# A decoder pair on one core: the norm's factor is applied to the results of two layers instead of to their inputs

## The chip, the cores and the metric

The kernel runs on one core of one Trainium2 chip. The metric is the time of one execution on the device, in microseconds (us). Three executions were timed, and one more was profiled.

## The reference, cut to what matters

Two transformer blocks run on 512 tokens of width 1024. Each block adds the results of its layers to a running sum `x`, and each layer reads a normed copy of that sum. Two layers matter here: the feed-forward layer at the end of block 1, whose first product has 4096 columns, and the memory attention of block 2, whose queries have 1024 columns.

```
def rms_norm(x, w):
    x32 = x.astype(f32)
    y = x32 * lax.rsqrt(jnp.mean(x32 * x32, axis=-1, keepdims=True) + EPS)
    return (y * w.astype(f32)).astype(x.dtype)

# end of block 1 (what the kernel computes)
h = rms_norm(x, norm2_w)
x = x + square(relu(h @ ffn_w1)) @ ffn_w2

# memory attention of block 2
n = rms_norm(h, norm_mem)
q = (n @ w_mem_q).reshape(B, S, MEM_HEADS, MEM_HEAD_DIM)
```

The norm has two parts: a gain for each column (`w`) and one factor for each token (the reciprocal root of the mean square).

## The kernel before, in words

**Layout.** Activations are kept turned, with columns on the 128 partitions and the 512 tokens along the free side. The running sum `res` is eight tiles of 128x512, `xt(0)` to `xt(7)`. A result tile of a layer is 128 output columns by 512 tokens in one PSUM bank. A layer with 32 such tiles is `up0` to `up31` (first feed-forward product), one with eight is `wo0` to `wo7` (output projection of block 1's mixers), `mx0` to `mx7` (the same of block 2) or `memq0` to `memq7` (memory queries). `down` (tiles `dn`) is the second feed-forward product.

**Three matmuls for one.** Weights and activations are fp32, and each is split into a rounded high part and a low rest, both of type fp32r. A tile is made by `features` (line 1730) with 8 steps k of three matmuls: high x high, low activation x high weight, high activation x low weight.

**Weights.** SP loads 1 MB of weights into one of three slots of `ring`; a slot holds two parts, one per tile. ScalarE (ACT) rounds a part to `w_high` (`round_weights`, line 596) and GpSimd (POOL) makes the rest `w_low` (`split_weights`, line 613). There are two buffers, so a part is rounded when the tile two before it is filled. The call `ahead(name)` on ACT's queue does this: at tile m it rounds the part of tile m + 2.

**Order.** Each engine has a program written out by hand, with semaphores between them: `filled` waits for a tile's last matmul, `taken` for the instruction that has read a bank. Tiles `up` turn over four banks, so `up4` needs the bank of `up0`.

**The norm between two layers** (lines 749 to 826). VectorE (DVE) adds each of the eight finished tiles to `res` (`add_to_residual`, line 2489). ACT squares each of them into `sq` (`big_square`, 755), POOL sums the squares into `acc` (`big_sum`, 773 and 776), TensorE (PE) adds over the partitions by a product with ones (`big_total`, 783), and ACT turns this into the factor `rb` by Ln and Exp (`big_factor`, 789 and 791). Then, for each k, DVE multiplies `xt(k)` by gain and factor into a buffer (`big_apply`, 814; four buffers in `prob` and `prob_t`), ACT rounds it to `act_high` (`big_round`, 824) and DVE makes `act_low` (811). The first tile of the next layer follows k by k.

**Eviction.** For `up`, ACT does relu from the bank and then the square (2219, 2220). For `memq`, ACT copies (2069).

**Beside it.** While PE is in `up`, DVE computes the angles and the sine inputs for block 2's rotary embedding (lines 2502 to 2516, 27 instructions). They need the positions and a table of constants, which POOL loads (1666, 1668) behind the split of `up3` on its queue. At `up16` ACT computes the sines.

Of the kernel before, what the change touches and what calls it, by code (L numbers as in the profile page):

```python
# [28 lines left out]
ALU = mybir.AluOpType  # L29
# [8 lines left out]
S = 512  # L38
# [93 lines left out]
def two_blocks(nc, A, out):  # L132
# [3 lines left out]
    with ctx:  # L136
# [3 lines left out]
        def sem(name):  # L140
            return ctx.enter_context(nc.semaphore(name))
# [59 lines left out]
        def ar(i, n=1):  # L201
            return arena[:, i * S:(i + n) * S]
# [32 lines left out]
        big_ss = sem("big_ss")  # L235
        big_rb = sem("big_rb")
        big_out = sem("big_out")
        nrm_sq = sem("nrm_sq")
        nrm_ss = sem("nrm_ss")
        nrm_rb = sem("nrm_rb")  # L240
# [202 lines left out]
        use_banks(0, 1, 2, 3)  # L443
        for m in range(8):
            plan(f"wo{m}", "dve")
        UP0 = len(tiles)
        for m in range(32):
            plan(f"up{m}", "act", f"up{m // 2}", m % 2 == 1)
        DOWN0 = len(tiles)
        def plan_down(name):  # L450

# [52 lines left out]
        for m in range(8):  # L504
            plan(f"mx{m}", "dve")
        for m in range(8):
            plan(f"memq{m}", "act", f"mem_q{m // 2}", m % 2 == 1)
        for m in range(8):
            plan(f"memo{m}", "dve")
        for i in range(11):  # L510
# [267 lines left out]
        def big_total(eng, name):  # L778

            b = big_at[name]  # L780
            w = bigs[b][3]
            eng.wait_ge(big_add, 8 * b + 8)
            nc.tensor.matmul(bank[BIG_BANK][:, 0:w], ones, acc[:, 0:w], start=True, stop=True).then_inc(big_ss, 1)
# [33 lines left out]
                    rest(k - 1)  # L817
            rest(7)

        def big_round(eng, name):  # L820

            for k in range(8):
# [42 lines left out]
        def in_parts(eng, name):  # L865
            eng.wait_ge(part_out, split_src_at[name] + 1)

        def round_hidden(eng, name, parts, n, before, up):

            filled(eng, f"{up}{n - 1}")  # L870
            for k in range(n):
                if k >= 8:
                    eng.wait_ge(hidden_used, before + k - 7)
                taken(eng, f"{up}{k}")
# [824 lines left out]
        def _(eng):  # L1699
# [253 lines left out]
                norm_sums(eng, f"y{g}")  # L1953
            for m in range(8):
                features(f"wo{m}", parts="y" if m == 0 else None)
            big_total(eng, "ffn1")
            for m in range(32):
                features(f"up{m}", big="ffn1" if m == 0 else None)
            down("dn", "h", "wd", 32)
            big_total(eng, "mix")  # L1960
            for h in range(4):
# [72 lines left out]
            big_total(eng, "mem")  # L2034
            for m in range(8):
                features(f"memq{m}", big="mem" if m == 0 else None)
            taken(eng, "memq7")
            eng.wait_ge(mem_back, 32)
            attend_pe(eng, N_GQA, N_ALL)
# [20 lines left out]
        def _(eng):  # L2060
# [142 lines left out]
                if name in split_big_at:  # L2203
                    big_round(eng, name)

            big_norm("ffn1", "wo", keep_ahead=True)
# [15 lines left out]
            round_hidden(eng, "h", "wd", 32, 0, "up")  # L2222
# [84 lines left out]
            big_norm("mem", "mx", keep_ahead=True)  # L2307
            for m in range(8):
                take(f"memq{m}", ar(MEMQ + m))
                ahead(eng, f"memq{m}")  # L2310

            def pair_end_mem(eng, u):
# [37 lines left out]
        def _(eng):  # L2350
# [140 lines left out]
            for k in range(KT):  # L2491
                add_to_residual(f"wo{k}", k)
            big_apply(eng, "ffn1")
# [5 lines left out]
            eng.wait_ge(pos_in, 16)  # L2499
            eng.wait_ge(const2_in, 16)  # L2500
            dve = nc.vector
            link(eng, "dve", dve.tensor_copy(angle, pos_i.bitcast(I32)))
            link(eng, "dve", dve.tensor_scalar(angle, angle, const("rate"), None, ALU.mult))
            link(eng, "dve", dve.tensor_scalar(whole_i.bitcast(I32), angle, 1 / TURN, None, ALU.mult))
            link(eng, "dve", dve.tensor_copy(fold, whole_i.bitcast(I32)))
            for c in (C1, C2, C3):
                link(eng, "dve", dve.scalar_tensor_tensor(angle, fold, -c, angle, ALU.mult, ALU.add))
            for i, t in enumerate((sin16, cos16)):
                link(eng, "dve", dve.tensor_scalar(t, angle, math.pi / 2 * i, None, ALU.add))
                for _ in range(2):  # L2510
                    link(eng, "dve", dve.tensor_scalar(fold, t, math.pi, -TURN, ALU.is_gt, ALU.mult))
                    link(eng, "dve", dve.tensor_tensor(t, t, fold, ALU.add))
                    link(eng, "dve", dve.tensor_scalar(fold, t, -math.pi, TURN, ALU.is_lt, ALU.mult))
                    link(eng, "dve", dve.tensor_tensor(t, t, fold, ALU.add))
                pi = float(np.nextafter(np.float32(math.pi), np.float32(0)))
                dve.tensor_scalar(t, t, pi, -pi, ALU.min, ALU.max).then_inc(trig_dve, 1)
# [4 lines left out]
            link(eng, "dve", dve.tensor_tensor(mx, lb[:, :, 0, :], lb[:, :, 1, :], ALU.max))  # L2521
            dve.tensor_tensor(e[:, :, 0, :], lb[:, :, 0, :], mx, ALU.subtract)
            dve.tensor_tensor(e[:, :, 1, :], lb[:, :, 1, :], mx, ALU.subtract).then_inc(low_dve, 1)
            eng.wait_ge(low_act, 1)
            link(eng, "dve", dve.tensor_tensor(mx, e[:, :, 0, :], e[:, :, 1, :], ALU.add))
            link(eng, "dve", dve.reciprocal(low_max, low_max))
            link(eng, "dve", dve.tensor_tensor(low.rearrange("p (d h) -> p d h", h=4), mx, e[:, :, 0, :], ALU.mult))
            link(eng, "dve", dve.tensor_scalar(one_low, low, -1.0, 1.0, ALU.mult, ALU.add))
            link(eng, "dve", dve.tensor_scalar(nsink, sink_sb[:, :], -1.0, None, ALU.mult))
            for k in range(32):  # L2530
                part_rest(eng, f"h{k}")
            for k in range(KT):
# [87 lines left out]
                if m:  # L2620
                    part_rest(eng, f"g{m - 1}")
            part_rest(eng, "g7")
            for k in range(8):
                add_to_residual(f"mx{k}", k)
            big_apply(eng, "mem")

            def rests_of_head(eng, u):

# [66 lines left out]
```

## Time and profile before

| | |
|---|---|
| three timed executions | 2073.63, 2080.94 and 2081.39 us, median 2080.94 |
| the profiled execution | 2080.77 us, with a span of 2078.9 us on the core |
| busy share of the span | PE 91%, PE weight loads 69%, DVE 40%, ACT 35%, POOL 33% |
| mean granted TensorE clock | 0.936 of full speed |
| the chain that ended last | PE 73%, issue 11%, POOL 6%, DVE 5%, ACT 4% |

The span runs from the first to the last instruction; the execution's own time is 1.9 us longer. PE is busy nearly always, so an average says little about where it waits. In the lists, a line is: start in us, length in us, engine, line, operation, output <- inputs; in brackets the idle time of the engine before it, and what ended that.

### The profile page before, as it was taken

Reading aid. Unit: us, or ns where it says so; the run is one execution under the profiler, and the core shown is the slowest. Engines: PE = TensorE matmul, PEld = TensorE weight load, DVE = VectorE, ACT = ScalarE, POOL = GpSimd, SP = SyncE. Lnnn points to the kernel's source line nnn. Section 1 sums busy time; section 2 is a strip of 40 time slices with the busy share of each in tenths; the row PEclk is TensorE's granted clock in tenths of the full one; section 3 lists DMA queues with packets and bytes.
Section 4 is the critical chain, followed back from the end, with each engine's and each line's share of the span. In section 5 each row is a group of like instructions: output and inputs, shape, how many; then the busy total and the mean of one; then the engine's idle time right before and its main releaser. Section 6 shows DMA issues by size and latency. Waiting matters only on the chain.

```text
span 2078.9 us, 21428 instructions
## 1 busy us (share of the span) xinstructions
PE 1901.0 (91%) x8370; PEld 1440.6 (69%) x8370; DVE 831.7 (40%) x1416; ACT 734.7 (35%) x1328; POOL 693.4 (33%) x376
## 2 busy tenths in 40 slices
PE   5998789998889998997989989997989989999996
PEld 3786455664568887885866667775668768887784
DVE  2302233454424003444145567775323244354443
ACT  4122132336533433223344344444233333223322
POOL 3332100001144443445322245552242434444343
PEclk9989658998999999998999999999989999999997
DMA  4422211111024232222211111111321123222221
GB/s 154 106 75 70 63 41 41 61 61 61 16 65 129 87 96 87 96 102 81 71 61 46 57 31 51 47 37 60 122 80 63 48 75 101 89 94 102 81 81 41
DMA packets 122197, 152.27 MB, mean 73 GB/s; under 512 B 8779, under 2 KB 110561, under 8 KB 121458
## 3 DMA queue, kind: packets, MB, share of 16 engines
q1 hardware_dynamic: 118016, 136.80, 20.6%
q0 software_dynamic: 2384, 11.76, 1.5%
q10 hardware_dynamic: 1698, 2.35, 0.3%
q8 instruction: 67, 1.10, 0.2%
q14 instruction: 32, 0.26, 0.0%
HBM read 144.90 MB, written 6.00 MB: 73 GB/s over the span
## 4 chain that ended last, share of the span: by engine, by line
PE 73%; issue 11%; POOL 6%; DVE 5%; ACT 4%; ACTq 1%; DMA 0%; POOLq 0%; DVEq 0%
PE bank L1730 35%; PE bank L1787 13%; POOL w_low L613 4%; PE bank L1103 3%; POOL acc L776 2%; PE bank L1936 2%; PE bank L1487 2%; PE bank L1745 2%; PE bank L1054 2%; PE bank L1939 2%; PE bank L965 2%; PE bank L2030 1%; PE bank L1888 1%; PE bank L973 1%; PE bank L696 1%
## 5 line engine op out<-in xcount | busy, mean ns | idle before, releaser
L613 POOL TENSOR_TENSOR w_low<-ring,w_high 128x1024 fp32r<-128x1024 f32 x224 | 541.8, 2420 | 972.8 <-ACT w_high L596 972.7
L1730 PE MATMUL bank<-act_high,w_high 128*128 128x512 f32 x1328 | 541.0, 407 | 26.8 <-DVE act_low L811 23.9
L1730 PE MATMUL bank<-act_low,w_high 128*128 128x512 f32 x1328 | 523.8, 394 | 0.0
L1730 PE MATMUL bank<-act_high,w_low 128*128 128x512 f32 x1328 | 523.7, 394 | 0.0
L596 ACT ACTIVATE w_high<-ring 128x1024 fp32r<-128x1024 f32 x224 | 235.4, 1053 | 373.8 <-PE bank L1787 202.7
L1730 PEld LDWEIGHTS bank<-act_high,w_high 128*128 128x128 f32 x1328 | 253.1, 191 | 105.1 <-issue 39.4
L1730 PEld LDWEIGHTS bank<-act_high,w_low 128*128 128x128 f32 x1328 | 252.8, 190 | 54.9
L1730 PEld LDWEIGHTS bank<-act_low,w_high 128*128 128x128 f32 x1328 | 254.0, 191 | 49.2 <-issue 2.2
L863 DVE TENSOR_TENSOR act_low<-arena,act_high 128x512 fp32r<-128x512 f32 x73 | 133.2, 1842 | 234.3 <-ACT act_high L857 234.3
L1787 PE MATMUL bank<-act_high,w_high 128*128 128x512 f32 x432 | 172.5, 399 | 17.3 <-DVE act_low L863 9.8
L1787 PE MATMUL bank<-act_low,w_high 128*128 128x512 f32 x432 | 171.7, 397 | 0.0
L1787 PE MATMUL bank<-act_high,w_low 128*128 128x512 f32 x432 | 171.3, 396 | 0.0
L1787 PEld LDWEIGHTS bank<-act_high,w_high 128*128 128x128 f32 x432 | 83.5, 193 | 36.4 <-issue 18.8
L2069 ACT ACTIVATE arena<-bank 128x512 f32<-128x512 f32 (+3 forms) x51 | 30.0, 589 | 201.7 <-PE bank L1730 168.9
L1787 PEld LDWEIGHTS bank<-act_low,w_high 128*128 128x128 f32 x432 | 83.4, 193 | 17.6
L1787 PEld LDWEIGHTS bank<-act_high,w_low 128*128 128x128 f32 x432 | 83.3, 193 | 17.5
L2489 DVE TENSOR_TENSOR res<-res,bank 128x512 f32<-128x512 f32 x40 | 27.5, 688 | 146.4 <-PE bank L1730 107.6
L1103 PE MATMUL bank<-prob_t,arena 128*64 128x128 f32 (+1 forms) x432 | 69.4, 289 | 0.0
L718 DVE SCALAR_TENSOR_TENSOR arena<-arena,col_sb,rb 128x512 f32<-128x512 f32 (+3 forms) x31 | 24.2, 796 | 95.9 <-ACT rb L710 95.8
L2652 DVE SCALAR_TENSOR_TENSOR arena<-arena,col_sb 128x512 f32<-128x512 f32 x22 | 60.8, 2765 | 0.8
L1072 ACT ACTIVATE prob_t<-bank 128x256 f32<-128x256 f32 (+4 forms) x56 | 22.3, 398 | 108.0 <-PE bank L1054 108.0
L1103 PEld LDWEIGHTS bank<-prob_t,arena 128*64 128x64 f32 (+1 forms) x432 | 45.5, 138 | 16.6 <-issue 14.4
(316 smaller groups left out, 2434.1 us busy)
## 6 DMA issues: line engine op xcount, KB each, us to landing
ring<-in_ffn_w SPq DMA_DIRECT2D x32, 1024.0 KB, 5.4
ring<-in_w_in SPq DMA_DIRECT2D x28, 1024.0 KB, 5.3
ring<-in_w_up SPq DMA_DIRECT2D x22, 1024.0 KB, 5.1
ring<-in_w_down SPq DMA_DIRECT2D x11, 1024.0 KB, 5.0
ring<-in_w_mem_kv SPq DMA_DIRECT2D x8, 1024.0 KB, 5.3
ring<-in_cmp_w SPq DMA_DIRECT2D x4, 1024.0 KB, 5.5
ring<-in_w_out SPq DMA_DIRECT2D x4, 1024.0 KB, 5.4
ring<-in_w_mix_out SPq DMA_DIRECT2D x4, 1024.0 KB, 5.2
```

The lines of the kernel that those rows point to most:

```text
L596: nc.scalar.activation(part(w_high, name), raw_part(name), ACT.Copy).then_inc(w_rounded, 1)
L613: nc.gpsimd.tensor_tensor(part(w_low, name), raw_part(name), part(w_high, name).bitcast(F32), ALU.subtract).then_inc(w_split, 1)
L776: nc.gpsimd.tensor_tensor(acc[:, 0:w], acc[:, 0:w], s_k, ALU.add).then_inc(big_add, 1)
L863: nc.vector.tensor_tensor(low, src, high.bitcast(F32), ALU.subtract).then_inc(part_out, 1)
L965: last = nc.tensor.matmul(b[:, 0:w], ar(AQ + h // 2)[r, qs], keys, start=True, stop=kind != "cmp")
L1054: last = nc.tensor.transpose(b[0:w, i * P:(i + 1) * P], p[:, i * P:i * P + w], ident)
L1103: last = nc.tensor.matmul(o, v, prob_t[0:r, (u % 2) * S + i * P:(u % 2) * S + (i + 1) * P], start=i == 0 and kind not in ("slc", "win"), s ...
L1487: last = nc.tensor.matmul(bank[at % 2][:, cs], keys[:, cs], qs[:, cs], start=True, stop=True)
L1730: last = nc.tensor.matmul(b[0:rows, :], w[:, k, 0:rows], a, start=k == 0 and n == 0, stop=k == KT - 1 and n == 2)
L1745: last = nc.tensor.matmul(b[:, t * cols:(t + 1) * cols], a[:, t * P:(t + 1) * P], w[:, k, c0:c0 + cols], start=k == 0 and n == 0, stop=k = ...
L1787: ins = nc.tensor.matmul(banks[m][:, :], w_, a, start=k == 0 and p == 0, stop=k == n - 1 and p == 2)
L2652: dve.scalar_tensor_tensor(c, g[:, 2:S + 2], w[2], c, ALU.mult, ALU.add).then_inc(conv2_out, 1)
```

## The change

The gain is still multiplied onto the activations, but the token's factor is not. It is multiplied onto the results when DVE evicts them. Since the factor is positive, relu(a) times the factor is relu of a times the factor.

- DVE multiplies only the gain, with `big_gain`, four of them already between the additions. It makes the rests with `big_low`.
- ACT rounds the first two parts, squares the last tile, rounds the other six, and then makes the factor (`big_norm_behind`).
- PE computes `up0` (or `memq0`) before the sum over partitions.
- DVE evicts all 32 tiles `up` and all 8 `memq`. For `up`, ACT only squares, and it does so behind the weights of the tile after next and a wait for DVE.
- DVE's angle block `trig` stands behind the eviction of `up1`; two short blocks stand behind `up12` and `up20`.

```
 PE   for m in range(8):
          features(f"wo{m}", parts="y" if m == 0 else None)
-     big_total(eng, "ffn1")
      for m in range(32):
          features(f"up{m}", big="ffn1" if m == 0 else None)
+         if m == 0:
+             big_total(eng, "ffn1")

 ACT
+     def big_norm_behind(name, tile_name):
+         for k in range(KT):
+             ahead(eng, f"{tile_name}{k}")
+             if k == KT - 1:
+                 filled(eng, f"{tile_name}{k}")
+                 big_round(eng, name, (0, 1))
+             taken(eng, f"{tile_name}{k}")
+             big_square(eng, name, k)
+         big_round(eng, name, range(2, KT))
+         big_factor(eng, name)
...
-         b = filled(eng, f"up{m}")
-         link(eng, "act", nc.scalar.activation(ar(m), b[:, :], ACT.Relu))
-         nc.scalar.activation(ar(m), ar(m), ACT.Square).then_inc(taken_act, 1)
+         filled(eng, f"up{m}")
          ahead(eng, f"up{m}")
+         taken(eng, f"up{m}")
+         nc.scalar.activation(ar(m), ar(m), ACT.Square).then_inc(up_sq, 1)
...
 DVE
+     def add_and_scale(name, tile_name):
+         for k in range(KT):
+             add_to_residual(f"{tile_name}{k}", k)
+             if k < 4:
+                 taken(eng, f"{tile_name}{k}")
+                 big_gain(eng, name, k)
+         taken(eng, f"{tile_name}7")
+         for k in range(KT):
+             big_low(eng, name, k)
+             if 1 <= k < KT - 3:
+                 eng.wait_ge(big_out, 8 * big_at[name] + k)
+                 big_gain(eng, name, k + 3)
...
+     for m in range(32):
+         b = filled(eng, f"up{m}")
+         eng.wait_ge(big_rb, big_at["ffn1"] + 1)
+         dve.scalar_tensor_tensor(ar(m), b[:, :], 0.0, rb[:, 0:S], ALU.max, ALU.mult).then_inc(taken_dve, 1)
+         if m == 1:
+             trig()
...
+     add_and_scale("mem", "mx")
+     for m in range(8):
+         b = filled(eng, f"memq{m}")
+         eng.wait_ge(big_rb, big_at["mem"] + 1)
+         dve.tensor_tensor(ar(MEMQ + m), b[:, :], rb[:, 0:S], ALU.mult).then_inc(taken_dve, 1)
```

How the instructions stand now is shown for two engines. On DVE, at the step from `wo` to `up`, the order before was this (`act_low` is the rest of an activation, `strips` holds the angles, L814 is the product with gain and factor):

```order
L2489 TENSOR_TENSOR res<-res,bank 128x512 x8
L814 SCALAR_TENSOR_TENSOR prob<-res,col_sb,rb 128x512 x2
L811 TENSOR_TENSOR act_low<-prob,act_high 128x512
L814 SCALAR_TENSOR_TENSOR prob_t<-res,col_sb,rb 128x512
...
L811 TENSOR_TENSOR act_low<-prob_t,act_high 128x512 x2
L2502 CAST strips<-strips 128x512
L2503 TENSOR_SCALAR strips<-strips,const_sb 128x512
```

On DVE at the same place, with the change:

```order
L825 TENSOR_SCALAR prob_t<-res,col_sb 128x512
L2519 TENSOR_TENSOR res<-res,bank 128x512 x4
L831 TENSOR_TENSOR act_low<-prob,act_high 128x512 x2
L825 TENSOR_SCALAR prob<-res,col_sb 128x512
...
L831 TENSOR_TENSOR act_low<-prob_t,act_high 128x512 x2
L2584 SCALAR_TENSOR_TENSOR arena<-bank,rb 128x512 x2
L2550 CAST strips<-strips 128x512
L2551 TENSOR_SCALAR strips<-strips,const_sb 128x512
```

The rests no longer stand behind the factor `rb`. Two evictions (L2584) stand ahead of the first instruction on the positions (L2550), and the other 30 behind the last one.

On ACT, from the last squares of `wo` on, the order with the change is this (L598 rounds a weight part, L837 an activation, L2251 is the square of an `up` tile):

```order
L598 ACTIVATE w_high<-ring 128x1024
L837 ACTIVATE act_high<-prob 128x512 x2
L757 ACTIVATE sq<-res 128x512
L837 ACTIVATE act_high<-prob_t 128x512 x2
...
L791 ACTIVATE rb<-bank,eps_t 128x512
L793 ACTIVATE rb<-rb 128x512
L598 ACTIVATE w_high<-ring 128x1024
L2251 ACTIVATE arena<-arena 128x512
```

The rounding of the activations has moved ahead of the factor. From there on, weight parts (`up2`, `up3`, ...) and squares (`up0`, `up1`, ...) alternate, and each square waits for DVE's eviction. POOL's order is the same in both kernels.

## Rows read from the trace of the kernel before

**Rows 1.** Page, busy time of each engine over the span.
```profile
PE 1901.0 (91%) x8370; PEld 1440.6 (69%) x8370; DVE 831.7 (40%) x1416; ACT 734.7 (35%) x1328; POOL 693.4 (33%) x376
```
**Rows 2.** Timeline of PE around the step from wo to up.
```profile
596.06 0.39 PE L1730 MATMUL bank<-act_high,w_low 128*128 128x512 f32 x1
601.29 2.08 PE L783 MATMUL bank<-acc,const_sb 128*128 128x512 f32 x2 [4.84 <-POOL acc L776]
607.07 0.76 PE L1730 MATMUL bank<-act_high,w_high 128*128 128x512 f32 x1 [3.70 <-DVE act_low L811]
609.76 0.48 PE L1730 MATMUL bank<-act_high,w_high 128*128 128x512 f32 x1
```
**Rows 3.** Windows: stretch, length, busy PE, PEld, DVE, ACT, POOL, granted clock, DMA.
```profile
607.00:610.00 3.00, 2.94 (x7) 2.23 (x8) 3.00 (x5) 1.27 (x2) 0.00 (x0) 0.51 0.00 0
```
**Rows 4.** Timeline of ACT, from the end of wo into up.
```profile
596.54 1.06 ACT L596 ACTIVATE w_high<-ring 128x1024 fp32r<-128x1024 f32 x1 [3.86 <-PE bank L1730]
597.51 0.61 ACT L755 ACTIVATE sq<-res 128x512 f32<-128x512 f32 x1
616.36 0.60 ACT L2219 ACTIVATE arena<-bank 128x512 f32<-128x512 f32 x1 [1.78 <-PE bank L1730]
621.84 0.60 ACT L2219 ACTIVATE arena<-bank 128x512 f32<-128x512 f32 x1 [3.27 <-PE bank L1730]
```
**Rows 5.** Timeline of POOL, the same stretch.
```profile
597.68 2.34 POOL L613 TENSOR_TENSOR w_low<-ring,w_high 128x1024 fp32r<-128x1024 f32 x1 [1.80 <-ACT w_high L596]
599.98 1.26 POOL L776 TENSOR_TENSOR acc<-acc,sq 128x512 f32<-128x512 f32 x1
624.12 2.39 POOL L613 TENSOR_TENSOR w_low<-ring,w_high 128x1024 fp32r<-128x1024 f32 x1 [3.08 <-ACT w_high L596]
627.03 0.55 POOL L1668 DMA_DIRECT2D strips<-in_positions  x1
```
**Rows 6.** Chain that ended last, one piece of 595 to 615 us.
```profile
607.58 0.60 DVE act_low L811
```
**Rows 7.** Timeline of DVE, first and last row around the 27 angle instructions.
```profile
635.00 0.43 DVE L2502 CAST strips<-strips 128x512 f32<-128x512 int32 x1 [19.71 <-DMA strips<-in_positions]
660.71 0.16 DVE L2521 TENSOR_TENSOR cols<-col_sb 128x8 f32<-128x8 f32 x1
```
**Rows 8.** Instructions on the tile strips, 600 to 680 us: ns min/median/max.
```profile
L2511 DVE TENSOR_SCALAR strips<-cmp_bias x4: 426/427/2573, 643.6 to 655.8; 128x512 f32<-128x512 f32 x4
L2512 DVE TENSOR_TENSOR cmp_bias<-cmp_bias,strips x4: 692/693/2767, 644.1 to 656.2; 128x512 f32<-128x512 f32 x4
L2513 DVE TENSOR_SCALAR strips<-cmp_bias x4: 427/428/2630, 644.8 to 657.0; 128x512 f32<-128x512 f32 x4
L2509 DVE TENSOR_SCALAR cmp_bias<-strips x2: 420/1460/2500, 641.1 to 650.9; 128x512 f32<-128x512 f32 x2
L2503 DVE TENSOR_SCALAR strips<-strips,const_sb x1: 2502/2502/2502, 635.5 to 635.5; 128x512 f32<-128x512 f32 x1
```
**Rows 9.** DMA issues of 615 to 640 us: KB each, median us to landing.
```profile
strips<-in_positions POOLq DMA_DIRECT2D x1, 256.0 KB, 8.0
```
**Rows 10.** Instructions on the tile acc: ns min/median/max.
```profile
L783 PE MATMUL bank<-acc,const_sb x12: 592/1061/1223, 27.8 to 2059.1; 128*128 128x512 f32 x12
```
**Rows 11.** Timeline of ACT, POOL and PE around the step from up to down.
```profile
785.55 0.60 ACT L2219 ACTIVATE arena<-bank 128x512 f32<-128x512 f32 x1 [3.23 <-PE bank L1730]
786.72 1.04 ACT L596 ACTIVATE w_high<-ring 128x1024 fp32r<-128x1024 f32 x1
787.84 2.35 POOL L613 TENSOR_TENSOR w_low<-ring,w_high 128x1024 fp32r<-128x1024 f32 x1 [3.05 <-ACT w_high L596]
790.99 0.77 PE L1787 MATMUL bank<-act_high,w_high 128*128 128x512 f32 x1 [5.47 <-DVE act_low L863]
```
**Rows 12.** Timeline of DVE and ACT around the step from mx to memq.
```profile
1525.80 0.69 DVE L2489 TENSOR_TENSOR res<-res,bank 128x512 f32<-128x512 f32 x1 [4.75 <-PE bank L1730]
1545.65 0.60 ACT L2069 ACTIVATE arena<-bank 128x512 f32<-128x512 f32 x1 [1.77 <-PE bank L1730]
```

More of the change, by code:

```diff
@@ L237, in two_blocks @@
         big_out = sem("big_out")
+        up_sq = sem("up_sq")
         nrm_sq = sem("nrm_sq")
@@ L447, in two_blocks @@
         for m in range(32):
-            plan(f"up{m}", "act", f"up{m // 2}", m % 2 == 1)
+            plan(f"up{m}", "dve", f"up{m // 2}", m % 2 == 1)
         DOWN0 = len(tiles)
@@ L506, in two_blocks @@
         for m in range(8):
-            plan(f"memq{m}", "act", f"mem_q{m // 2}", m % 2 == 1)
+            plan(f"memq{m}", "dve", f"mem_q{m // 2}", m % 2 == 1)
         for m in range(8):
@@ L818, in big_apply, with big_gain, big_low, big_round @@
             rest(7)
-        def big_round(eng, name):
-            for k in range(8):
+        def big_gain(eng, name, k):
+            src, _, gain, _ = bigs[big_at[name]]
+            nc.vector.tensor_scalar(big_before(k), src(k), col(gain, k), None, ALU.mult).then_inc(big_tmp, 1)
+        def big_low(eng, name, k):
+            high, low = nt(k)
+            eng.wait_ge(big_high, 8 * split_big_at[name] + k + 1)
+            nc.vector.tensor_tensor(low, big_before(k), high.bitcast(F32), ALU.subtract).then_inc(big_out, 1)
+        def big_round(eng, name, ks=range(8)):
+            for k in ks:
                 eng.wait_ge(big_tmp, 8 * split_big_at[name] + k + 1)
@@ L866, in in_parts, with round_hidden @@
             eng.wait_ge(part_out, split_src_at[name] + 1)
-        def round_hidden(eng, name, parts, n, before, up):
+        def round_hidden(eng, name, parts, n, before, up, ready=None):
             filled(eng, f"{up}{n - 1}")
@@ L873, in round_hidden @@
                     eng.wait_ge(hidden_used, before + k - 7)
-                taken(eng, f"{up}{k}")
+                if ready:
+                    eng.wait_ge(ready, k + 1)
+                else:
+                    taken(eng, f"{up}{k}")
                 part_round(eng, f"{name}{k}")
@@ L2033, in _ @@
                 features(f"mx{m}", parts="g" if m == 0 else None)
-            big_total(eng, "mem")
             for m in range(8):
                 features(f"memq{m}", big="mem" if m == 0 else None)
+                if m == 0:
+                    big_total(eng, "mem")
             taken(eng, "memq7")
@@ L2204, in big_norm @@
                     big_round(eng, name)
-            big_norm("ffn1", "wo", keep_ahead=True)
+            def big_norm_behind(name, tile_name):
[8 more added lines that the diff above has]
+                big_factor(eng, name)
+            big_norm_behind("ffn1", "wo")
             for m in range(32):
@@ L2217, in _ @@
                     nc.scalar.activation(low_e, low_e, ACT.Exp).then_inc(low_act, 1)
-                b = filled(eng, f"up{m}")
-                link(eng, "act", nc.scalar.activation(ar(m), b[:, :], ACT.Relu))
-                nc.scalar.activation(ar(m), ar(m), ACT.Square).then_inc(taken_act, 1)
+                filled(eng, f"up{m}")
                 ahead(eng, f"up{m}")
-            round_hidden(eng, "h", "wd", 32, 0, "up")
+                taken(eng, f"up{m}")
+                nc.scalar.activation(ar(m), ar(m), ACT.Square).then_inc(up_sq, 1)
+            round_hidden(eng, "h", "wd", 32, 0, "up", up_sq)
             big_norm("mix", "dn", then="qa1")
@@ L2306, in _ @@
                 part_round(eng, f"g{k}")
-            big_norm("mem", "mx", keep_ahead=True)
+            big_norm_behind("mem", "mx")
             for m in range(8):
-                take(f"memq{m}", ar(MEMQ + m))
+                filled(eng, f"memq{m}")
                 ahead(eng, f"memq{m}")
@@ L2489, in add_to_residual @@
                 nc.vector.tensor_tensor(xt(k), xt(k), b[:, :], ALU.add).then_inc(taken_dve, 1)
-            for k in range(KT):
-                add_to_residual(f"wo{k}", k)
-            big_apply(eng, "ffn1")
+            def add_and_scale(name, tile_name):
[10 more added lines that the diff above has]
+                        big_gain(eng, name, k + 3)
+            add_and_scale("ffn1", "wo")
+            dve = nc.vector
             TURN = 2 * math.pi
@@ L2498, in _ @@
             C3 = TURN - C1 - C2
[L2499 to L2516, printed above, removed]
             lb = col_sb[:, col_at["lb"]:col_at["lb"] + 16].rearrange("p (d e h) -> p d e h", e=2, h=4)
@@ L2520, in _ @@
             mx = low_max.rearrange("p (d h) -> p d h", h=4)
[L2521 to L2526, printed above, removed]
@@ L2527, in _, with trig @@
-            link(eng, "dve", dve.tensor_tensor(low.rearrange("p (d h) -> p d h", h=4), mx, e[:, :, 0, :], ALU.mult))
-            link(eng, "dve", dve.tensor_scalar(one_low, low, -1.0, 1.0, ALU.mult, ALU.add))
-            link(eng, "dve", dve.tensor_scalar(nsink, sink_sb[:, :], -1.0, None, ALU.mult))
+            def trig():
+                eng.wait_ge(pos_in, 16)
+                eng.wait_ge(const2_in, 16)
+                link(eng, "dve", dve.tensor_copy(angle, pos_i.bitcast(I32)))
+                link(eng, "dve", dve.tensor_scalar(angle, angle, const("rate"), None, ALU.mult))
+                link(eng, "dve", dve.tensor_scalar(whole_i.bitcast(I32), angle, 1 / TURN, None, ALU.mult))
+                link(eng, "dve", dve.tensor_copy(fold, whole_i.bitcast(I32)))
+                for c in (C1, C2, C3):
+                    link(eng, "dve", dve.scalar_tensor_tensor(angle, fold, -c, angle, ALU.mult, ALU.add))
+                for i, t in enumerate((sin16, cos16)):
+                    link(eng, "dve", dve.tensor_scalar(t, angle, math.pi / 2 * i, None, ALU.add))
+                    for _ in range(2):
+                        link(eng, "dve", dve.tensor_scalar(fold, t, math.pi, -TURN, ALU.is_gt, ALU.mult))
+                        link(eng, "dve", dve.tensor_tensor(t, t, fold, ALU.add))
+                        link(eng, "dve", dve.tensor_scalar(fold, t, -math.pi, TURN, ALU.is_lt, ALU.mult))
+                        link(eng, "dve", dve.tensor_tensor(t, t, fold, ALU.add))
+                    pi = float(np.nextafter(np.float32(math.pi), np.float32(0)))
+                    dve.tensor_scalar(t, t, pi, -pi, ALU.min, ALU.max).then_inc(trig_dve, 1)
@@ new lines, in low_exponents, with low_bounds @@
+            def low_exponents():
+                link(eng, "dve", dve.tensor_tensor(mx, lb[:, :, 0, :], lb[:, :, 1, :], ALU.max))
+                dve.tensor_tensor(e[:, :, 0, :], lb[:, :, 0, :], mx, ALU.subtract)
+                dve.tensor_tensor(e[:, :, 1, :], lb[:, :, 1, :], mx, ALU.subtract).then_inc(low_dve, 1)
+            def low_bounds():
+                eng.wait_ge(low_act, 1)
+                link(eng, "dve", dve.tensor_tensor(mx, e[:, :, 0, :], e[:, :, 1, :], ALU.add))
+                link(eng, "dve", dve.reciprocal(low_max, low_max))
+                link(eng, "dve", dve.tensor_tensor(low.rearrange("p (d h) -> p d h", h=4), mx, e[:, :, 0, :], ALU.mult))
+                link(eng, "dve", dve.tensor_scalar(one_low, low, -1.0, 1.0, ALU.mult, ALU.add))
+                link(eng, "dve", dve.tensor_scalar(nsink, sink_sb[:, :], -1.0, None, ALU.mult))
@@ L2530, in _ @@
+            for m in range(32):
[4 more added lines that the diff above has]
+                    trig()
+                if m == 12:
+                    low_exponents()
+                if m == 20:
+                    low_bounds()
             for k in range(32):
@@ L2622, in _ @@
             part_rest(eng, "g7")
-            for k in range(8):
-                add_to_residual(f"mx{k}", k)
-            big_apply(eng, "mem")
+            add_and_scale("mem", "mx")
[3 more added lines that the diff above has]
+                dve.tensor_tensor(ar(MEMQ + m), b[:, :], rb[:, 0:S], ALU.mult).then_inc(taken_dve, 1)
             def rests_of_head(eng, u):
```

## The prediction

> **What bounds the kernel now.** The page comes first. PE is busy for 1901.0 of 2078.9 us [rows 1], so a change pays only where PE waits. The second view is PE's timeline at the step from `wo` to `up`. The last matmul of `wo7` starts at 596.06; the first of `up0` starts at 607.07. Between them lie a wait of 4.84 us for POOL's sum, the product with ones and 3.70 us until the first rest [rows 2]. Then `up0` itself runs slowly: the sum, the factor, the product with it and the rests come k by k, and `up0` is full when ACT takes it at 616.36 [rows 4]. The steady pace is (785.55 - 621.84) / 30 = 5.46 us a tile, 0.227 us a matmul [rows 4, 11]. The step from `mx` to `memq` has the same form: from 1525.80 (last tile of `mx` full) to 1545.65 (`memq0` full), 19.85 us [rows 12], against 596.54 to 616.36, 19.82 us, here [rows 4].
>
> The third view is DVE's timeline in `up`. Before, DVE has nothing to evict there. It waits 19.71 us for the positions and then computes for 25.7 us, 635.00 to 660.71 [rows 7]. Nobody waits for it, so this costs nothing. With the change 30 evictions stand behind it.
>
> **Term 1, the step from `wo` to `up`: a gain.** With the change the first rest waits for no factor. At 596.54 ACT rounds the weights of `up1` as before and is free for the next operation at 597.51 [rows 4]; in that place it now rounds activation 0, done near 598.1. DVE would make the rest at once, but POOL splits `up1` from 597.68 to 600.02 [rows 5]. An instruction of DVE that meets a split is held: the same shape takes 2767 instead of 692 ns, and 2630 instead of 427 [rows 8]. So I let rest 0 end one rest behind the split, at 600.6 (0.60 each [rows 6]). POOL's last addition, 1.26 us [rows 5], is waiting too. I let it go first, so that rest 1 ends at 602.4. Then each k costs DVE one gain and one rest, 0.43 + 0.60 [rows 8, 6], for four k, and the last three only 0.60: rest 7 ends near 607.7. Its three matmuls and the last one's run-out (0.227, 0.227, 0.4) fill `up0` at 608.6, not 616.36.
>
> The product with ones moves behind `up0`. Its two instructions took 2.08 us at the low clock [rows 2]; the fastest of its kind has 592 ns [rows 10], so about 1.0 us for both on a warm engine. `up1` starts 616.36 - 608.6 - 1.0 = **6.7 us earlier** and is full at 615.1. The bounds: nothing gained if every rest still met POOL, and 9 us if none did (rest 0 at 598.8, no addition ahead of rest 1).
>
> That collision is where a rule of the Trainium skill can be weighed. SBUF — State Buffer, section "Who interferes with whom", says that a VectorE instruction with two SBUF inputs and a GpSimd instruction that reads SBUF exclude one another for the whole instruction, and that whichever starts first decides. The rows on `strips` agree that the whole instruction is held. The rule leaves open who goes first when both wait for the end of a split; if it were DVE, rest 1 would end 1.2 us sooner, and over two steps the sum would be 2.4 us lower.
>
> The factor comes about 2.3 us after `up0`: 1.0 for the sum, and an estimate of 0.6 each for Ln and Exp, as ACT's other passes over a tile take [rows 4]. Behind it ACT rounds the weights of `up2` (1.06 [rows 4]) and POOL splits them (2.4 [rows 5]): ready 5.8 us after `up0`, while PE needs them after 1.0 + 5.46. The cover is 0.7 us.
>
> **Term 2, the angle block in DVE's queue: a loss.** I count from the fill of `up1`. ACT rounds the weights of `up3` at once and POOL splits them until 3.5. Behind that split, in POOL's unchanged queue, come the two loads. In the trace the split begins at 624.12 (2.39 us), the second load is issued at 627.03 [rows 5], lands 8.0 us later [rows 9] and lets DVE begin at 635.00 [rows 7]. So 8.5 us after the split, at 12.0. DVE has evicted `up1` by 0.8 and stands at the wait, with `up2` to `up31` behind it.
>
> The 27 instructions took 25.7 us; five of them met a split and lost (2573 - 427) + (2767 - 693) + (2630 - 428) + (2500 - 420) + (2502 - 428) = 10.6 us [rows 8]. With the change POOL has split `up4` by 9 and then has nothing, because ACT is held: it waits for DVE to take `up2` before it goes on to the weights of `up5`. So the block takes 15.1 us and ends at 27.1.
>
> Then come the eviction of `up2` (0.7, as an addition from a bank takes [rows 12]), ACT's square (0.6), the weights of `up5` rounded (1.05) and split (2.4): 31.9. PE has the weights of `up2`, `up3` and `up4`, 3 x 5.46 = 16.4 us of work. **It stands still for 15.5 us.** The bank would hold it too, but later: `up6` needs the bank of `up2`.
>
> After a wait PE runs slowly. Behind the 3.70 us of `wo` to `up` the granted clock is 0.51 of full, the 1.2 GHz level, from 607.00 to 610.00 [rows 3], and six matmuls take 607.07 to 609.76 [rows 2] instead of 1.36 us: **1.3 us lost**. I put this once behind the long wait. At the step itself DVE's 1.03 a k and three slow matmuls (1.3) are close; the difference, up to 1 us, stays in the bounds. Behind it nothing is late twice, since DVE and ACT need some 2.5 us a tile of 5.46.
>
> **Term 3, the step from `up` to `down`: a small gain.** ACT rounds the weights `wd1` behind relu and square, from 786.72, 1.17 us after it took `up31` at 785.55; POOL's split from 787.84 to 790.19 holds the first rest, and PE starts at 790.99 [rows 11]. Now ACT rounds first and DVE evicts beside it: **1.2 us earlier**.
>
> **Term 4, the step from `mx` to `memq`: a gain** as in term 1, with no angle block behind it: **6.7 us**. DVE's eviction (0.69) in ACT's place (0.60) ahead of the attention costs 0.1 [rows 12], which I leave out.
>
> Covered, at no cost: ACT loses 32 relus and 8 copies, DVE gains 40 evictions of 0.7 us and 16 gains, beside 5.46 us of PE a tile. The two short blocks behind `up12` and `up20` are a few instructions on 8 columns. The sines on ACT at `up16` find their inputs long ready.
>
> **The sum.** -6.7 + 15.5 + 1.3 - 1.2 - 6.7 = +2.2 us. The profiled execution took 2080.77 us, 0.2 below the median of the three timed ones, so the sum, made against it, stands for them; their spread is 7.8 us. Forecast: **2083 us**, no change: what the two steps give, the angle block takes back. I call a change real from 0.5%, 10.4 us, about what a measurement of this kernel can tell.
>
> **The rivals.**
> - *PE does not stand still in `up`.* If the two loads landed before `up1` is evicted, the block would end at 16, the weights of `up5` would come at 21, and most of the wait would be gone; without it the sum is -14.6, **2066 us**. Against it: the loads stand behind the split of `up3` on POOL, which can't begin before `up1` is full, and each took 8 us. For it: only that DVE's old wait of 19.71 us hurt nobody. Chance 0.10.
> - *The loads land later.* They run beside a load of 1 MB of weights and share the DMA engines with it. Each us of delay is a us of PE's wait, since DVE, ACT and PE stand in line behind it. From 8.2 us more, twice the 8.0 of the trace, the result is slower by over 0.5%: **2092 us** or more. Against it: the same neighbours were there before. Chance 0.08.
> - *The steps give nothing*, because the rests meet POOL again and again: the sum is +15.6 and the time **2096 us**. POOL has only one split and one addition there, which speaks against it. Chance 0.03.
> - The forecast keeps 0.79, with a range of its own of 2075 to 2091: 2.5 us for either step, 3 for the wait, and 5 for the spread of the runs.
>
> **How the numbers follow.** Faster takes the first rival and 0.01 of the forecast's low edge, 0.11. Slower takes the second and third, 0.11. The same keeps 0.78. The range, 2071 to 2093, takes in the forecast's own and the nearer part of either side; some 0.17 stays outside.
>
> **What would show it.** In the profile of the changed kernel: `up0` starting near 600.6 and full near 608.6, the product with ones behind it; DVE waiting for the positions right behind its second eviction, some 11 us, then about 15 us of angles with no instruction of 2.5 us; PE idle once, some 15 us, ahead of `up5`, released by POOL's `w_low`; `memq0` full some 12 us after `mx7`. The forecast is wrong if PE never waits in `up`, or if `up0` starts near 607 again.

## The result, and the profile after

The changed kernel takes 2086.18 us (median of 20 executions), the kernel before 2081.7 in the same comparison. The ratio is 1.0026, with a 95% interval of 1.0016 to 1.0037: 5.4 us more, 3.3 to 7.7 (the two medians alone lie 4.5 apart). The interval leaves out 1, so a small loss is there; it is below the bound of 0.5%, so by that bound it is no change, as forecast (2083).

The busy times on the page hardly move: PE has 1900.1 us where it had 1901.0 [rows 1], ACT 24.4 us less and DVE 18.3 more.

```profile
PE 1900.1 (91%) x8370; PEld 1442.4 (69%) x8370; DVE 850.0 (41%) x1456; ACT 710.3 (34%) x1288; POOL 693.7 (33%) x376
```

What moved is read from the waits of PE over the whole span. Two lines of the kernel before (engine, line, what it waited for; total, times, longest):

```profile
PE bank L783 <- POOL acc L776: 24.4, 6, 4.8
PE bank L1730 <- DVE act_low L811: 23.9, 14, 5.5
```

The same list of the changed kernel:

```profile
PE bank L1746 <- POOL w_low L615: 15.8, 1, 15.8
PE bank L1746 <- DVE act_low L813: 14.8, 10, 4.6
PE bank L785 <- POOL acc L778: 14.8, 4, 4.8
PE bank L1746 <- DVE act_low L831: 8.5, 2, 4.3
```

Two of the six waits for POOL's sum are gone (9.6 us). The waits for rests stay about the same in sum (23.9, now 14.8 + 8.5). Against that stands one wait that was not there: 15.8 us for `w_low`.

**The step from `wo` to `up`.** ACT rounds the weights of `up1` at 598.47, so all times here are 1.93 us later than the 596.54 of [rows 4], before the first place that differs. I count from there. PE's timeline, which answers to [rows 2]:

```profile
602.64 0.76 PE L1746 MATMUL bank<-act_high,w_high 128*128 128x512 f32 x1 [4.27 <-DVE act_low L831]
...
607.81 0.63 PE L1746 MATMUL bank<-act_high,w_low 128*128 128x512 f32 x1
608.23 0.50 PE L1746 MATMUL bank<-act_high,w_high 128*128 128x512 f32 x1
...
611.12 1.02 PE L785 MATMUL bank<-acc,const_sb 128*128 128x512 f32 x2
611.57 0.80 PE L1746 MATMUL bank<-act_high,w_high 128*128 128x512 f32 x1
612.21 0.40 PE L1746 MATMUL bank<-act_low,w_high 128*128 128x512 f32 x1
...
649.73 0.77 PE L1746 MATMUL bank<-act_high,w_high 128*128 128x512 f32 x1 [15.81 <-POOL w_low L615]
```

`up0` starts at 602.64, and twelve of its matmuls, until 608.23, run at half pace, most of them 0.43 us apart. The granted clock there is 0.50 of full, as in this window (columns as in [rows 3]):

```profile
604.00:606.00 2.00, 2.00 (x5) 1.49 (x5) 2.00 (x5) 1.03 (x2) 0.00 (x0) 0.50 0.95 307
```

The product with ones takes the 0.45 us from 611.12 to 611.57, and the matmul behind it stands 0.64 us ahead of the next one, to 612.21, where the steady pace is 0.23: the product costs some 0.9 us. DVE and POOL at the same place, the second answering to [rows 5] (the rests are L831, POOL's split L615, its addition L778):

```profile
600.15 4.03 DVE L831 TENSOR_TENSOR act_low<-prob,act_high 128x512 fp32r<-128x512 f32 x2 [1.05 <-ACT act_high L837]
...
608.09 1.28 DVE L831 TENSOR_TENSOR act_low<-prob_t,act_high 128x512 fp32r<-128x512 f32 x2
```
```profile
599.60 2.34 POOL L615 TENSOR_TENSOR w_low<-ring,w_high 128x1024 fp32r<-128x1024 f32 x1 [1.79 <-ACT w_high L598]
601.90 1.72 POOL L778 TENSOR_TENSOR acc<-acc,sq 128x512 f32<-128x512 f32 x1
```

Rest 0 is held until the split ends, goes first (PE starts on it at 602.64), and holds the addition (1.72 us, where it took 1.26 [rows 5]); rest 1 goes behind that. The last rest ends at 609.37, but PE is then behind it and fills `up0` near 611.1.

**The angle block.** DVE, which answers to [rows 7], and ACT, which answers to [rows 4] (L2251 is the square, L598 the rounding of weights):

```profile
617.63 0.69 DVE L2584 SCALAR_TENSOR_TENSOR arena<-bank,rb 128x512 f32<-128x512 f32 x1 [3.30 <-PE bank L1746]
629.68 0.43 DVE L2550 CAST strips<-strips 128x512 f32<-128x512 int32 x1 [11.36 <-DMA strips<-in_positions]
...
644.87 1.88 DVE L2584 SCALAR_TENSOR_TENSOR arena<-bank,rb 128x512 f32<-128x512 f32 x3
```
```profile
617.72 1.06 ACT L598 ACTIVATE w_high<-ring 128x1024 fp32r<-128x1024 f32 x1 [2.72 <-PE bank L1746]
...
645.58 0.63 ACT L2251 ACTIVATE arena<-arena 128x512 f32<-128x512 f32 x1 [21.37 <-DVE arena L2584]
```

DVE evicts `up1`, waits 11.36 us for the positions, computes for 15.2 us, and then finds three full banks (x3). ACT has stood 21.37 us at its wait for `up2`, with the weights of `up5` behind that wait, and PE stands 15.81.

**The step from `up` to `down`**, ACT and PE, which answer to [rows 11]:

```profile
798.46 1.06 ACT L598 ACTIVATE w_high<-ring 128x1024 fp32r<-128x1024 f32 x1 [3.86 <-PE bank L1746]
```
```profile
802.75 0.55 PE L1803 MATMUL bank<-act_high,w_high 128*128 128x512 f32 x1 [4.41 <-DVE act_low L876]
```

ACT rounds `wd1` as soon as `up31` is full, and PE waits 4.41 us where it waited 5.47.

**The step from `mx` to `memq`**, DVE (the addition of `mx7` and the eviction of `memq1`):

```profile
1537.30 0.69 DVE L2519 TENSOR_TENSOR res<-res,bank 128x512 f32<-128x512 f32 x1 [4.75 <-PE bank L1746]
...
1556.41 0.69 DVE L2688 TENSOR_TENSOR arena<-bank,rb 128x512 f32<-128x512 f32 x1 [3.31 <-PE bank L1746]
```

`memq1` is full 19.1 us after `mx7`. Before, it was one tile of 5.44 us behind the 1545.65 of [rows 12], so 25.3 after the 1525.80.

Laid against each other, from the end of `wo`:

| place | before | after | step's share | forecast |
|---|---|---|---|---|
| `up1` full | 25.3 | 19.2 | -6.1 | -6.7 |
| `up31` full | 189.0 | 200.0 | +17.0 | +16.8 |
| `down` starts | 194.5 | 204.3 | -1.1 | -1.2 |
| `mx7` full | 929.3 | 938.8 | -0.3 | 0 |
| `memq1` full | 954.6 | 957.9 | -6.2 | -6.7 |
| end of the span | 1482.4 | 1485.7 | 0.0 | 0 |

The traces differ by 3.4 us from the end of `wo` on, against 2.2 forecast and 3.3 to 7.7 timed.

### The profile page after: what moved, and what is told of

It is laid out like the page before. It is cut to its first block, busy times and chain, and to the rows that moved or that the text cites. A ratio compares the mean times of both kernels' runs of the same rounds, so it can differ in the third digit from the quotient of the medians.

```text
span 2084.2 us, 21471 instructions
## 1 busy us (share of the span) xinstructions
PE 1900.1 (91%) x8370; PEld 1442.4 (69%) x8370; DVE 850.0 (41%) x1456; ACT 710.3 (34%) x1288; POOL 693.7 (33%) x376
## 4 chain that ended last, share of the span: by engine, by line
PE 78%; issue 6%; DVE 5%; ACT 5%; POOL 4%; DMA 1%; ACTq 1%; POOLq 0%; DVEq 0%
PE bank L1746 39%; PE bank L1803 13%; PE bank L1119 3%; POOL w_low L615 2%; PE bank L1952 2%; PE bank L1503 2%; PE bank L1761 2%; PE bank L1070 2%; PE bank L1955 2%; POOL acc L778 2%; PE bank L981 2%; PE bank L2047 1%; PE bank L1904 1%; PE bank L698 1%; PE bank L989 1%
## 5 line engine op out<-in xcount | busy, mean ns | idle before, releaser
L615 POOL TENSOR_TENSOR w_low<-ring,w_high 128x1024 fp32r<-128x1024 f32 x224 | 541.1, 2416 | 978.6 <-ACT w_high L598 978.5
L1746 PE MATMUL bank<-act_high,w_high 128*128 128x512 f32 x1328 | 542.9, 409 | 41.9 <-POOL w_low L615 15.8
L598 ACT ACTIVATE w_high<-ring 128x1024 fp32r<-128x1024 f32 x224 | 236.0, 1055 | 514.2 <-PE bank L1746 292.1
L2087 ACT ACTIVATE arena<-bank 128x512 f32<-128x512 f32 (+3 forms) x43 | 25.2, 587 | 174.3 <-PE bank L1746 141.5
L2584 DVE SCALAR_TENSOR_TENSOR arena<-bank,rb 128x512 f32<-128x512 f32 x32 | 21.9, 691 | 137.7 <-PE bank L1746 133.4
```

What stands on the lines that cost most here:

```text
L598: nc.scalar.activation(part(w_high, name), raw_part(name), ACT.Copy).then_inc(w_rounded, 1)
L615: nc.gpsimd.tensor_tensor(part(w_low, name), raw_part(name), part(w_high, name).bitcast(F32), ALU.subtract).then_inc(w_split, 1)
L1746: last = nc.tensor.matmul(b[0:rows, :], w[:, k, 0:rows], a, start=k == 0 and n == 0, stop=k == KT - 1 and n == 2)
```

## The experiments

The theory is the sum of the prediction: about 6 us gained at either step, 17 lost behind the angle block. The rivals are a loss that lies in DVE's eviction itself, and a wait that only moves.

**1 and 2. Half of the change each.** The first kernel keeps the new order for `mx` and `memq` only, the second for `wo` and `up` only; in the other layer the functions of before are called:

```
 first:   big_norm("ffn1", "wo", keep_ahead=True)   big_norm_behind("mem", "mx")
 second:  big_norm_behind("ffn1", "wo")             big_norm("mem", "mx", keep_ahead=True)
```

> The change at the step from mx to memq alone; the first feed-forward layer stays as before. Theory (the steps give about 6 each, the angle block takes 17 back): memq1 is full 19 us after mx7 instead of 25.3, so the time is 6.1 below before, about 2075.6, ratio 0.9971. Rival (what is lost lies in the eviction by DVE, with the factor awaited at each tile, and not in the angle block): no gain here, 2081 or more.

> The change at the first feed-forward layer alone; the memory queries stay as before. Theory: -6.1 at the step from wo to up, +15.8 and +1.3 for the standstill behind up4, -1.1 at the step to down: 9.9 above before, about 2091.6, ratio 1.0048. Rival (the losses are spread over both layers, about the same per tile): some 4 above before, 2086.

The first took 2075.95 us, ratio 0.9981 (0.9966 to 0.9996), 4.0 less than before; in its trace `memq1` is full 18.8 us after `mx7`. The second took 2091.22, ratio 1.0059 (1.0042 to 1.0076), 12.3 more. They add up to +8.3, beside the +5.4 of the whole change, within what the intervals leave (3.1 and 3.5 us). So the two layers differ in sign, and the rivals that put the loss into DVE's eviction as such, in both layers, fall: the memory queries are evicted by DVE too and gain. In the trace of the second, PE's only new wait is the known one:

```profile
PE bank L1746 <- POOL w_low L615: 15.8, 1, 15.8
```

**3. The angle block in pieces.** `trig` is now a generator, `angles`, that stops after each instruction, and three are taken from it behind each eviction from `up4` on. All else is as in the changed kernel (the stops are left out here):

```
-                if m == 1:
-                    trig()
+                if m >= 4:
+                    for _ in range(3):
+                        next(angles, None)
```

> The changed kernel with the angle block cut into pieces of three instructions, one behind each eviction from up4 to up12, when the loads have landed. Theory: no wait of PE between up0 and up31, 15.8 and 1.3 us less than the changed kernel, about 2069, ratio to before 0.994. Three instructions and an eviction are 2.6 us, 4.7 where one meets POOL's split, and PE needs 5.44 for a tile. Rival (the eviction by DVE costs time by itself, through the wait of ACT's square for DVE): about 2086 as the changed kernel. Rival (the waits only move, to the splits that meet the angle instructions): in between, with PE waiting for w_low several times for one or two us.

2071.46 us, ratio 0.9945 (0.9926 to 0.9964): 11.4 less than before, some 17 less than the changed kernel. PE's waits between 580 and 830 us, all there are:

```profile
PE bank L1803 <- DVE act_low L876: 4.4, 1, 4.4
PE bank L1746 <- DVE act_low L831: 4.3, 1, 4.3
```

None in `up`. DVE's timeline shows a piece between the evictions of `up4` and `up5`; its third instruction meets POOL's split (2.50 us), and 1.41 us are still left over:

```profile
638.39 0.69 DVE L2596 SCALAR_TENSOR_TENSOR arena<-bank,rb 128x512 f32<-128x512 f32 x1 [4.75 <-PE bank L1746]
639.00 0.42 DVE L2550 CAST strips<-strips 128x512 f32<-128x512 int32 x1
639.45 0.49 DVE L2552 TENSOR_SCALAR strips<-strips,const_sb 128x512 f32<-128x512 f32 x1
639.97 2.50 DVE L2554 TENSOR_SCALAR strips<-strips 128x512 int32<-128x512 f32 x1
643.89 0.69 DVE L2596 SCALAR_TENSOR_TENSOR arena<-bank,rb 128x512 f32<-128x512 f32 x1 [1.41 <-PE bank L1746]
```

The same 27 instructions cost 17 us in one piece behind `up1` and nothing in nine pieces from `up4` on. That is the whole of the loss. The run changes two things at once, the cut and the later place, where the loads have landed; one piece behind `up4` was not tried.

**4. The loads earlier.** POOL issues the two loads ahead of the splits of `up2` and `up3`:

```
+            eng.wait_ge(big_out, 16)
+            eng.dma_start(const_sb[...], ...).then_inc(const2_in, 16)
+            eng.dma_start(pos_i.bitcast(I32), ...).then_inc(pos_in, 16)
             split_weights(eng, "up3")
```

> The changed kernel with the two loads of the angle block issued by POOL before the splits of up2 and up3, as soon as the eight rests are done. Theory: they land near 617.5 instead of 629.7, DVE does not wait for them behind up1, begins the angles 11.4 earlier and loses up to 2.1 at each of two splits: PE's standstill is 4.4 to 8.6 instead of 15.8, the time 2075 to 2079. Rival (the bank or the order on ACT sets the end of the standstill whatever the loads do): 2086 as the changed kernel. Rival (the loads take longer there, beside the loads of weights): between the two.

2079.5 us, ratio 0.9996 (0.9986 to 1.0006): 6 less than the changed kernel, and PE stands still for 8.6 us:

```profile
PE bank L1745 <- POOL w_low L615: 8.6, 1, 8.6
```

DVE does not wait for the loads at all, since the angles follow the eviction of `up1` (622.07) at once, but two of their instructions meet splits:

```profile
622.68 0.42 DVE L2549 CAST strips<-strips 128x512 f32<-128x512 int32 x1
...
623.65 2.50 DVE L2551 TENSOR_SCALAR strips<-strips 128x512 int32<-128x512 f32 x1
...
628.83 2.58 DVE L2556 TENSOR_SCALAR cmp_bias<-strips 128x512 f32<-128x512 f32 x1
```

The wait for the loads (11.4) less two collisions (4.2) is 7.2, the fall of the standstill from 15.8 to 8.6. The time lies just above the 2075 to 2079 expected, the 8.6 at the upper end of what was expected. So the standstill is the loads' wait and the block, end to end: the loads' wait gone, the block in one piece still costs 8.6, the two collisions included.

**5. ACT not held.** ACT squares a tile two tiles later, so the rounding of weights runs ahead of its wait for DVE:

```
                 filled(eng, f"up{m}")
                 ahead(eng, f"up{m}")
-                taken(eng, f"up{m}")
-                nc.scalar.activation(ar(m), ar(m), ACT.Square).then_inc(up_sq, 1)
+                if m >= 2:
+                    taken(eng, f"up{m - 2}")
+                    nc.scalar.activation(ar(m - 2), ar(m - 2), ACT.Square).then_inc(up_sq, 1)
...
```

> The changed kernel with ACT's square (and its wait for DVE) two tiles behind the rounding of the weights. Theory (it is ACT, held at the wait for DVE, that keeps the weights of up5 back; the bank of up2 would hold PE later): the weights of up5 and up6 are ready in time and PE runs to the end of up5, 10.9 us further; the angle block now meets two splits and ends 4.2 later, so PE stands 9 to 10.5 instead of 15.8, released by DVE's eviction and not by w_low; the time is 2080 to 2082. Without the two collisions the standstill is 6. Rival (the bank, or DVE alone, sets the restart): 15.8 as before, 2086.

2078.4 us, ratio 1.0004 (0.999 to 1.0018); by the ratios 4.6 less than the changed kernel, with intervals that just meet. PE now waits for the eviction, which frees the bank of `up2`, and 10.6 us instead of 15.8:

```profile
PE bank L1746 <- DVE arena L2588: 10.6, 1, 10.6
```

So the order on ACT, not the bank, set the end of the 15.8. The bank would hold PE by itself too, later, as the prediction had said in a clause; some 4 of the 10.6 are two splits that the block now meets (2.58 us for an instruction of 0.43, 4.22 for three that take 2.14).

**6. Two activations rounded before the weights.** The call `ahead(wo7)` moves behind `big_round(eng, name, (0, 1))`; one execution was taken, for its trace.

> The changed kernel with activations 0 and 1 rounded before the weights of up1 (and memq1), so that POOL's split starts 1.1 later and rests 0 and 1 are done before it. Theory (rests, split and the last addition share one budget of time; who goes first moves the start of up0, not its end): up0 starts 1.5 after wo7 is full instead of 4.3, but rest 7 ends only some 0.5 earlier, and up1 starts about 0.5 earlier. Rival (the start of up0 sets its end, as PE runs at half pace from there): up1 starts some 2.5 earlier.

`up0` starts early, at 604.49, 1.6 after `wo7` is full, and the last rest ends 0.5 earlier than in the changed kernel, counted from there, as the theory says. But both expectations were wrong about `up1`: it starts 0.8 later. (The one time, 2093.44 us, is too little to compare.) PE's timeline:

```profile
604.49 0.47 PE L1746 MATMUL bank<-act_high,w_high 128*128 128x512 f32 x1 [1.61 <-DVE act_low L831]
...
608.17 0.50 PE L1746 MATMUL bank<-act_high,w_high 128*128 128x512 f32 x1 [2.07 <-DVE act_low L831]
...
610.19 0.80 PE L1746 MATMUL bank<-act_high,w_high 128*128 128x512 f32 x1 [1.06 <-DVE act_low L831]
...
616.36 1.02 PE L785 MATMUL bank<-acc,const_sb 128*128 128x512 f32 x2
```

And windows of this kernel (stretch, length, busy PE, PEld, DVE, ACT, POOL, granted clock, DMA):

```profile
604.00:606.00 2.00, 1.51 (x6) 1.05 (x6) 1.34 (x3) 2.00 (x5) 0.90 (x1) 1.00 0.00 0
...
610.00:612.00 2.00, 1.81 (x4) 1.49 (x5) 2.00 (x5) 1.27 (x3) 0.00 (x0) 0.50 1.03 343
612.00:614.00 2.00, 2.00 (x6) 1.54 (x5) 1.34 (x3) 0.20 (x1) 0.00 (x0) 0.50 0.16 54
614.00:616.00 2.00, 2.00 (x6) 1.53 (x6) 0.00 (x0) 0.00 (x0) 0.00 (x0) 0.53 0.03 8
```

PE starts at full rate, runs dry twice more, while the split holds rest 2 and the addition holds DVE's gain ahead of rest 3, and only then falls to half of full, the 1.2 GHz level, for the rest of `up0`. The slow stretch is the same in kind as in the changed kernel, but ends later.

**7. All eight rounded before the weights**, and the product with ones and the factor behind the second tile:

```
                     if k == KT - 1:
                         filled(eng, f"{tile_name}{k}")
-                        big_round(eng, name, (0, 1))
+                        big_round(eng, name)
+                    ahead(eng, f"{tile_name}{k}")
...
-                if m == 0:
+                if m == 1:
                     big_total(eng, "ffn1")
```

> The changed kernel with all eight activations rounded before the weights of up1 (and memq1), so that POOL's split stands behind the rests, and with the product with ones and the factor behind up1 (memq1). Theory: rest 7 ends 7.2 after wo7 is full instead of 11, up1's weights are split 9.5 after, up1 starts 9.5 to 10 after instead of 13.2; with the 0.5 of the product back behind up1 each step gains 2 to 3.5, the time is 2079 to 2082. The standstill behind up4 stays at 15.8. Rival (half pace sets the end of up0): up1 starts later than 10.5 and the steps gain 1 or less each.

2078.47 us, ratio 0.9994 (0.9977 to 1.0011): 6.6 less than the changed kernel. In its trace the split of `up1` stands behind the rests, and PE has two short breaks:

```profile
599.89 0.47 PE L1746 MATMUL bank<-act_high,w_high 128*128 128x512 f32 x1 [1.61 <-DVE act_low L831]
...
607.96 0.47 PE L1746 MATMUL bank<-act_high,w_high 128*128 128x512 f32 x1 [1.21 <-POOL w_low L615]
```
```profile
599.00:601.00 2.00, 1.11 (x5) 0.97 (x6) 1.96 (x5) 1.73 (x4) 0.00 (x0) 1.00 0.00 0
...
604.00:606.00 2.00, 1.96 (x9) 1.33 (x8) 1.54 (x3) 1.87 (x3) 0.57 (x1) 1.00 0.00 0
```

`wo7` is full at 598.31, and `up1` starts at 607.96, 9.65 after that, instead of 611.57 - 598.47 = 13.1. The granted clock stays at 1.00, so here no half pace follows the start. The standstill behind `up4` is 15.1 us, a little under the 15.8 expected.

**8. Both, the pieces and the order of rounding.**

> The angle block in pieces of three from up4 on, and all eight activations rounded before the weights as in the run before this one. Theory: both gains add, 10.2 for the pieces and 4 to 7 for the steps against before: 2064 to 2068, ratio 0.992. Rival (the later factor and the pieces collide, DVE falls behind): PE waits in up, 2071 or more.

2061.69 us, ratio 0.9913 (0.9895 to 0.9931), 18.1 less than before: faster than both kernels, some 2 us below the expected range, and as much as the two gains together, 11.4 for the pieces (run 3 against before) and 6.6 for the order (run 7 against the changed kernel).

**9. The same at the step to `down`.** ACT rounds `h0` to `h2` ahead of the weights `wd1` and the last square:

```
             filled(eng, f"{up}{n - 1}")
             for k in range(n):
+                if ready and k == 3:
+                    ahead(eng, f"{up}{n - 1}")
+                    taken(eng, f"{up}{n - 1}")
+                    nc.scalar.activation(ar(n - 1), ar(n - 1), ACT.Square).then_inc(ready, 1)
...
+                if m == 31:
+                    break
```

> The kernel of the run before, and at the step from up to down the same order: ACT rounds the parts h0, h1 and h2 before the weights wd1 and the last square. Theory (what moved the start of up0 holds here: a split that starts behind the first rests, and a break of PE short enough that the granted clock stays at 1.00): PE breaks 1.6 instead of 4.4 between up31 and down and runs at full rate from there, where the slow stretch cost about 1.7 (nine matmuls at 0.427 instead of 0.23): 4 to 4.5 less than the kernel of the run before, 2057 to 2058, ratio to before 0.989. Rival (the rests of h3 and later then meet the split and PE waits further on): PE's wait only moves, 2061 to 2062.

2058.84 us, ratio 0.9906 (0.989 to 0.9923), 0.8 us above the expected range. PE at the start of `down`, first in run 8, then here:

```profile
782.26 0.77 PE L1803 MATMUL bank<-act_high,w_high 128*128 128x512 f32 x1 [4.41 <-DVE act_low L876]
```
```profile
777.12 0.39 PE L1750 MATMUL bank<-act_high,w_low 128*128 128x512 f32 x1
779.15 0.47 PE L1807 MATMUL bank<-act_high,w_high 128*128 128x512 f32 x1 [1.64 <-DVE act_low L876]
```

The break is 1.64 instead of 4.41, and the ninth matmul of `down` starts 4.3 us earlier, counted from the last of `up31`. In the timed ratios the two kernels are 0.0007 apart, well inside either interval, so the trace shows this gain and the times don't resolve it.

## Why the prediction was right

- **Steps 1 and 4, the gains.** Right in mechanism, some 0.5 us too high at either: -6.1 and -6.2 for -6.7. The rests came when I said (the last one 10.9 after the end of `wo`, 11.2 forecast; the sum counts two last rests of 0.60, where its sentence says three), but the last matmul did not follow it by one step: it starts 12.4 after the end of `wo`, 11.6 forecast, since PE's half pace from 602.64 to 608.23 had put it behind the rests. I had taken that as close to the pace of the rests and left up to 1 us in the bounds. The product with ones, put at 1.0, costs 0.9 with the slower matmul behind it.
- **The collision with POOL.** Rest 0 waits for the end of the split, as forecast. The rule of the Trainium skill that was weighed there (SBUF — State Buffer, section "Who interferes with whom": the whole instruction is held) is borne out by the trace again, with 4.03 us for two rests that take 1.28 later, and 1.72 for an addition of 1.26. What was left open, who goes first, came out as the sum had it: rest 0 went first, then POOL's addition, then rest 1, and so at both steps. So DVE did go first at the end of the split, but rest 1 did not end 1.2 us sooner by it, because the addition still came ahead of it.
- **Step 2, the angle block.** The standstill was 15.8 us (15.5 forecast), the six slow matmuls behind it run from 649.73 to 652.43 as those of [rows 2] do. Each piece of the chain was tried by itself: without the loads' wait 8.6, with ACT let go 10.6 and another releaser, with the block in pieces none.
- **Step 3** gave 1.1 for 1.2.
- **The rivals.** PE did stand still; the loads did not land later; the steps did give their gain. Covered work stayed covered: no other wait of PE in `up` is new.

The sum came out at +2.2, the trace at +3.4, the runs at +5.4 (3.3 to 7.7). The 1.2 between sum and trace are, by the table, 0.6 and 0.5 at the two steps, 0.2 behind the angle block and 0.1 at `down`, less 0.3 between `down` and `mx7`, whose cause is open. The sum lies a little below the interval of the runs, the trace at its lower end. What the runs show above the trace is not settled; the scatter told of at the end is of that size.

## What to carry to other kernels

An engine that had nobody behind it can carry a long block for free; once a bank or a weight waits behind it, the same block costs its whole time, its own wait included, less the cover that the buffers give. Taking it in pieces behind the evictions, once its inputs have landed, gave that back (17 us here). Ask of each wait that a change adds what stands behind it on its own engine: here the weights of `up5` stood behind a square that they do not need. At a step between two layers, let the split that shares DVE's time come behind the rests, so that the next layer's first tile runs through once it has started.

## What the runs showed of the hardware

- **An early start is not a fast one.** After a break of 1.6 us the granted clock stayed at 1.00 and no matmul of the first tile ran at half pace (run 7). After 4.3 us it was 0.50 for twelve matmuls (the changed kernel), after 15.8 us for only six. In run 6 the clock fell after a start at 1.00 and two further breaks, and `up0` was full later than with the late start. I had expected the start, or the last rest, to decide.
- **Landing times vary with the place.** The load of the positions took 8.0 us behind the split of `up3` in the kernel before [rows 9] and 7.9 in the changed one, but 5.7 in run 4, where it is issued some 11 us earlier than in the changed kernel. Why is open.
- **One span is a poor measure of a change of 5 us.** With the same program up to there, DVE took `wo7` at 598.41 in the profile of the changed kernel and at 603.12 in that of run 4; differences within one trace are steadier than the spans (PE's wait ahead of `up0` is 4.27 us in the one and 4.28 in the other).
